# A decoder layer on eight cores: linear unit run inside the first norm with another sigmoid, roots as exp of logs, equal column blocks

**Profile.** How to read it: one execution, slowest core, us unless ns; L and a number is a source line. 1 busy time by engine, 2 the same in 40 slices (tenths; PEclk the granted TensorE clock), 3 DMA queues, 4 the chain that set the end, 5 groups by cost and what they waited for, 6 DMA issues and landing times.

```text
span 1693.4 us, 26990 instructions; the slowest of 8 cores (1667.0 to 1693.4 us)
## 1 busy us (share of the span) xinstructions
PE 1329.0 (78%) x9496; PEld 703.8 (42%) x9496; DVE 721.0 (43%) x1613; ACT 525.0 (31%) x1332; POOL 340.9 (20%) x511
## 2 busy tenths in 40 slices
PE   1288899946755687667988632999899999999997
PEld 1143455423433575453444510235444444444443
DVE  2523345312598744654702968027312222122237
ACT  3431234322466624312424944014211100111114
POOL 3010110132365434211000020030042510134100
PEclk9999899977865557758999965899899999999999
DMA  8510310024412155367300079850044520243204
GB/s 188 164 34 4 63 27 1 5 60 114 109 38 42 43 125 110 76 159 197 110 0 1 2 204 325 287 90 2 13 53 57 71 27 0 26 60 39 35 6 195
DMA packets 117378, 133.78 MB, mean 79 GB/s; under 512 B 25054, under 2 KB 93022, under 8 KB 117215
## 3 DMA queue, kind: packets, MB, share of 16 engines
q1 hardware_dynamic: 63679, 97.94, 19.1%
q0 software_dynamic: 53568, 34.12, 15.5%
HBM read 142.21 MB, written 16.43 MB: 94 GB/s over the span
## 4 chain that ended last, share of the span: by engine, by line
PE 64%; DMA 10%; DVE 9%; issue 6%; SPq 5%; ACT 4%; POOL 1%; DVEq 0%; POOLq 0%; ACTq 0%
PE ps L369 35%; PE ps L2281 10%; PE ps L370 5%; SPq L1378 4%; PE ps L2105 3%; DMA KV_as<-cmk 3%; DMA xin_b<-x_p 2%; PE ps L706 2%; PE ps L1591 1%; DMA ndel_s<-Sn_ds 1%; PE ps L1615 1%; DMA S_ds<-sdel 1%; DVE nxn_m L424 1%; DVE msm_at L1958 1%; DVE pbf_at L1986 1%
## 5 line engine op out<-in xcount | busy, mean ns | idle before, releaser
L2314 DVE TENSOR_TENSOR aT_f<-ps,sgf_f 128x512 bf16<-128x512 f32 (+1 forms) x110 | 62.7, 586 | 256.8 <-ACT sgf_f L2291 256.8
L2281 PE MATMUL ps<-wdn_f,aT_f 128*128 128x512 bf16 (+1 forms) x748 | 162.4, 379 | 3.0 <-DVE aT_f L2314 3.0
L2291 ACT ACTIVATE sgf_f<-ps 128x512 f32<-128x512 f32 (+1 forms) x110 | 54.2, 513 | 338.0 <-PE ps L370 337.9
L369 PE MATMUL ps<-h_f,wg_f 128*128 128x512 bf16 (+1 forms) x770 | 155.8, 339 | 1.8 <-DVE x_x L2323 0.9
L369 PE MATMUL ps<-h_f,wu_f 128*128 128x512 bf16 (+1 forms) x770 | 155.6, 339 | 0.0
L369 PE MATMUL ps<-hT_m,wsl_m 128*128 128x512 bf16 (+2 forms) x742 | 144.4, 332 | 4.2 <-DVE unews_b L655 4.2
L374 POOL DMA_DIRECT2D wg_f<-w_gate x96 | 51.0, 581 | 449.8 <-PE ps L370 322.0
L2281 PEld LDWEIGHTS ps<-wdn_f,aT_f 128*128 128x128 bf16 (+1 forms) x748 | 72.2, 97 | 92.3 <-issue 5.7
L441 PE MATMUL ps<-idb_m,nxn_m 128*128 128x128 bf16 (+1 forms) x424 | 39.2, 247 | 81.0 <-DVE nxn_m L424 57.4
L369 PEld LDWEIGHTS ps<-h_f,wg_f 128*128 128x128 bf16 x770 | 65.9, 98 | 75.9 <-issue 3.7
L369 PEld LDWEIGHTS ps<-h_f,wu_f 128*128 128x128 bf16 x770 | 66.1, 98 | 73.8 <-issue 2.0
(11 more groups left out here) (380 smaller groups left out, 2566.0 us busy)
## 6 DMA issues: line engine op xcount, KB each, us to landing
KV_as<-cmk SPq DMA_DIRECT2D x16, 1024.0 KB, 20.7
KV_as<-cmv SPq DMA_DIRECT2D x16, 1024.0 KB, 5.5
U_u<-upad_up SPq DMA_DIRECT2D x128, 65.8 KB, 2.0
xin_b<-x_p SPq DMA_DIRECT2D x16, 512.0 KB, 4.1
S_ds<-sdel SPq DMA_DIRECT2D x32, 256.0 KB, 3.8
xr_o<-x_p SPq DMA_DIRECT2D x16, 512.0 KB, 4.1
y_p<-x_x SPq DMA_DIRECT2D x16, 512.0 KB, 2.6
wsl_m<-w_in POOLq DMA_DIRECT2D x48, 128.0 KB, 8.6
```

Of the source, the lines that this page charges most:

```text
L369: pe.e.matmul(out, lhsT=lhs(kc), rhs=rhs(kc), start=(kc == 0), stop=False)
L2281: ins = pe.e.matmul(ps[r % 8][:n, :], lhsT=aT[:, k, t * 128:t * 128 + n], rhs=wdn[half][:, k, :], start=(k == 0), stop=(k == 10))
L2291: act.e.activation(out=sgf[q % 2][:, 0:n], in_=ps[(q % 4) * 2][:, 0:n], func=AF.Silu).then_inc(*up("act_f", "sg", q))
L2314: dve.e.tensor_tensor(out=aT[:, gi * 2 + cc, t0:t0 + n], in0=ps[(q % 4) * 2 + 1][:, 0:n], in1=sgf[q % 2][:, 0:n], op=ALU.mult).then_inc(*u ...
```

**Starting point.**

- median of 3 runs (lowest to highest): 1697.63 us (1696.31 to 1788.1)
- the profiled execution, its own time: 1694.93 us
- span of its slowest core (1667.0 to 1693.4 us over the cores): 1693.4 us
- TensorE busy with matmuls: 1329.0 us (78%)
- VectorE, ScalarE, GpSimd busy: 721.0, 525.0, 340.9 us
- 0 to 40 us: DMA share, TensorE busy: 0.89, 4.90 us
- 40 to 80 us: DMA share, TensorE busy: 0.46, 11.28 us
- 120 to 160 us: TensorE, VectorE, ScalarE busy: 37.20, 10.67, 7.26 us
- 1260 to 1640 us (feed-forward): TensorE busy: 376.08 us of 380

**Computes.**

```python
def rms_norm(x, g, eps=1e-6):
    xf = x.astype(jnp.float32)
    y = xf * lax.rsqrt(jnp.mean(xf * xf, axis=-1, keepdims=True) + eps)
    return (y * g.astype(jnp.float32)).astype(x.dtype)

def parallel_mixer(h, conv_buf, sc_buf, s0, w_in, conv_w, conv_b, conv_ln_g, conv_ln_b, sc_w, a_log, dt_bias,
                   dn_norm, w_out):
    bsz, seq, _ = h.shape
    p = h @ w_in
    u = p[..., O_GLU_A:O_GLU_B] * jax.nn.sigmoid(p[..., O_GLU_B:O_QKV])
    c, new_conv_buf = causal_depthwise_conv(u, conv_buf, conv_w)
    c = jax.nn.silu(layer_norm(c + conv_b, conv_ln_g, conv_ln_b))
    qkv, new_sc_buf = causal_depthwise_conv(p[..., O_QKV:O_Z], sc_buf, sc_w)
    ...
    o = rms_norm(o, dn_norm) * jax.nn.silu(z)
    d = o.reshape(bsz, seq, DN_V).astype(h.dtype)
    y = jnp.concatenate([c, d], axis=-1) @ w_out
    return y, new_conv_buf, new_sc_buf, s_new.astype(h.dtype)

...

def swiglu(h, w_gate, w_up, w_down):
    return (jax.nn.silu(h @ w_gate) * (h @ w_up)) @ w_down

def decoder_layer(x, conv_buf, sc_buf, s0, mem_k, mem_v, norm_mix, w_in, conv_w, conv_b, conv_ln_g, conv_ln_b,
                  sc_w, a_log, dt_bias, dn_norm, w_out, norm_mem_q, w_mq, w_mo, norm_ffn, w_gate, w_up, w_down):
    y, conv_buf, sc_buf, s = parallel_mixer(rms_norm(x, norm_mix), conv_buf, sc_buf, s0, w_in, conv_w, conv_b,
                                            conv_ln_g, conv_ln_b, sc_w, a_log, dt_bias, dn_norm, w_out)
    x = x + y
    x = x + memory_attend(rms_norm(x, norm_mem_q), mem_k, mem_v, w_mq, w_mo)
    x = x + swiglu(rms_norm(x, norm_ffn), w_gate, w_up, w_down)
    return x, conv_buf, sc_buf, s
```

**Patch.** The linear unit runs in the same loop as the norm, one unit of 128 rows by one block in each step, six steps behind the tile; the order is now block by block, and a block's units follow the tiles that it needs. The sigmoid is an exp on ScalarE, then an add and a reciprocal on VectorE. In all three norms that share the functions the reciprocal root is a log and an exp on ScalarE, and VectorE has no part in it. Row slots grow from three to six. The gates come after the linear unit, with a weight tile of their own, and the samples' convolution on VectorE after the gates. The query projection takes blocks of 512, 512, 347, 347 and 346 columns, the feed-forward's gate and up blocks of 413, 413, 413, 413 and 412.

```diff
     BLK = [(i * 512, 512) for i in range(4)] + [(T, NS)]
+    BLKM = [(0, 512), (512, 512), (1024, 347), (1371, 347), (1718, 346)]
+    BLKF = [(i * 413, 413) for i in range(4)] + [(1652, 412)]
...
-    xin = [B.t([128, 1024], F32, "xin%d" % i) for i in range(3)]
+    xin = [B.t([128, 1024], F32, "xin%d" % i) for i in range(6)]
...
     def norm_act(act, j0, src, ns, ready, dst, step, lags=(0, 1, 2)):
         L = len(ns)
+        ir = step - lags[1]
+        if 0 <= ir < L:
+            j, n = j0 + ir, ns[ir]
+            act.wait_ge(*on("act_n", "sq", j))
+            if j >= 3:
+                act.wait_ge(*on("dve_n", "xn", j - 3))
+            act.e.activation(out=nrs[j % 3][:n, 1:2], in_=nrs[j % 3][:n, 0:1], func=AF.Ln, scale=1.0 / 1024,
+                             bias=1e-6).then_inc(*up("act_n", "ln", j))
         i = step - lags[0]
         if 0 <= i < L:
             j, n = j0 + i, ns[i]
...
             if j >= 1:
                 act.wait_ge(*on("act_n", "sq", j - 1))
             if j >= 3:
-                act.wait_ge(*on("dve_n", "xn", j - 3))
+                act.wait_ge(*on("act_n", "ln", j - 3))
             act.e.activation(out=njunk[:n, :], in_=src(i), func=AF.Square,
                              accum_out=nrs[j % 3][:n, 0:1]).then_inc(*up("act_n", "sq", j))
-        i = step - lags[1]
-        if 0 <= i < L:
-            j, n = j0 + i, ns[i]
-            act.wait_ge(*on("dve_n", "ms", j))
-            act.e.activation(out=nrs[j % 3][:n, 2:3], in_=nrs[j % 3][:n, 1:2],
-                             func=AF.Sqrt).then_inc(*up("act_n", "sd", j))
+        if 0 <= ir < L:
+            j, n = j0 + ir, ns[ir]
+            act.wait_ge(*on("act_n", "ln", j))
+            act.e.activation(out=nrs[j % 3][:n, 3:4], in_=nrs[j % 3][:n, 1:2], func=AF.Exp,
+                             scale=-0.5).then_inc(*up("act_n", "rc", j))
         i = step - lags[2]
         if 0 <= i < L and (j0 + i) % 2 == 0:
             j, n = j0 + i, ns[i]
...
     def norm_dve(dve, j0, src, ns, ready, dst, gain, step, lags=(0, 1, 2)):
         L = len(ns)
-        i = step - lags[0]
-        if 0 <= i < L:
-            j, n = j0 + i, ns[i]
-            dve.wait_ge(*on("act_n", "sq", j))
-            dve.e.tensor_scalar(out=nrs[j % 3][:n, 1:2], in0=nrs[j % 3][:n, 0:1], scalar1=1.0 / 1024, scalar2=1e-6,
-                                op0=ALU.mult, op1=ALU.add).then_inc(*up("dve_n", "ms", j))
         i = step - lags[1]
         if 0 <= i < L:
             j, n = j0 + i, ns[i]
-            dve.wait_ge(*on("act_n", "sd", j))
-            dve.e.reciprocal(out=nrs[j % 3][:n, 3:4], in_=nrs[j % 3][:n, 2:3]).then_inc(*up("dve_n", "rc", j))
             if j >= 3:
                 dve.wait_ge(*on("pe_n", "tp", j - 3))
             ready(dve, i)
-            dve.wait_ge(*on("dve_n", "rc", j))
+            dve.wait_ge(*on("act_n", "rc", j))
             dve.e.scalar_tensor_tensor(out=nxn[j % 3][:n, :], in0=src(i), scalar=nrs[j % 3][:n, 3:4],
                                        in1=gain(i)[:n, :], op0=ALU.mult, op1=ALU.mult).then_inc(*up("dve_n", "xn", j))
         i = step - lags[2]
...
+            if t >= 6:
+                sp.wait_ge(*on("dve_n", "xn", t - 6))
             src = x_tile(t) if t < JM else mem[(t - JM) * 128:(t - JM + 1) * 128, :]
-            sp.e.dma_start(out=xin[t % 3][:N19[t], :], in_=src).then_inc(*up16("xin%d" % (t % 3), t))
-        sp.e.dma_start(out=prb[:, 0:8], in_=pr_d[:, PR_ALOG:PR_ALOG + 8]).then_inc(*up16("prb"))
-        for g4 in range(4):
-            sp.e.dma_start(out=cc_in[:, g4, :], in_=cconv[g4 * 120:(g4 + 1) * 120, :]).then_inc(*up16("cc"))
+            sp.e.dma_start(out=xin[t % 6][:N19[t], :], in_=src).then_inc(*up16("xin%d" % (t % 6), t))
+            if t == 7:
+                sp.e.dma_start(out=prb[:, 0:8], in_=pr_d[:, PR_ALOG:PR_ALOG + 8]).then_inc(*up16("prb"))
+                for g4 in range(4):
+                    sp.e.dma_start(out=cc_in[:, g4, :], in_=cconv[g4 * 120:(g4 + 1) * 120, :]).then_inc(*up16("cc"))
...
         load_w(pool, wsl[0], w_in, 0, 8, 0, 512, "w0", ("ua",))
         load_w(pool, wsl[1], w_in, 0, 8, 512, 512, "w1", ("ub",))
-        pool.wait_ge(*on("pe_g", "mms"))
+        load_w(pool, wga, w_in, 0, 8, 3072, 8, "wga", ())
         load_w(pool, wsl[2], w_in, 0, 8, 1024, 512, "w2", ("q",))
 
     def pe_gates(pe):
-        pe.wait_ge(*on("w2", "g"))
+        pe.wait_ge(*on("wga"))
         normed(pe, J1 + 16)
+        pe.wait_ge(*on("dve_u", "u", NU - 1))
         for t in range(NT):
             ins = mm8(pe, ps[2][:, t * 8:t * 8 + 8], lambda kc: hT[:, kc, t * 128:(t + 1) * 128],
-                      lambda kc: wsl[2][:, kc, 0:8])
+                      lambda kc: wga[:, kc, :])
         ins.then_inc(*up("pe_g", "mm"))
         for half in range(2):
...
+    def glu_unit(g):
+        bi, c = g // 4, g % 4
+        return bi, c, BLK[bi][0], BLK[bi][1], 2 + (g % 2) * 2
...
+    def pe_glu(pe, g):
+        bi, c, t0, n, b = glu_unit(g)
+        if g == 0:
+            pe.wait_ge(*on("w0", "ua"))
+            pe.wait_ge(*on("w1", "ub"))
+        normed(pe, min(bi * 4 + 3, 16))
+        if g >= 2:
+            pe.wait_ge(*on("dve_u", "u", g - 2))
+        mm8(pe, ps[b][:, 0:n], lambda kc: wsl[0][:, kc, c * 128:(c + 1) * 128], lambda kc: hT[:, kc, t0:t0 + n])
+        mm8(pe, ps[b + 1][:, 0:n], lambda kc: wsl[1][:, kc, c * 128:(c + 1) * 128],
+            lambda kc: hT[:, kc, t0:t0 + n]).then_inc(*up("pe_u", "glu", g))
+
+    def act_glu(act, g):
+        bi, c, t0, n, b = glu_unit(g)
+        act.wait_ge(*on("pe_u", "glu", g))
+        if g >= 2:
+            act.wait_ge(*on("dve_u", "u", g - 2))
+        act.e.activation(out=sig[g % 2][:, 0:n], in_=ps[b + 1][:, 0:n], func=AF.Exp, scale=-1.0).then_inc(
+            *up("act_u", "sig", g))
+
+    def dve_glu(dve, g):
+        bi, c, t0, n, b = glu_unit(g)
+        dve.wait_ge(*on("act_u", "sig", g))
+        dve.e.tensor_scalar(out=sig[g % 2][:, 0:n], in0=sig[g % 2][:, 0:n], scalar1=1.0, scalar2=None,
+                            op0=ALU.add).then_inc(*up("dve_u", "sig1", g))
+        dve.wait_ge(*on("dve_u", "sig1", g))
+        dve.e.reciprocal(out=sig[g % 2][:, 0:n], in_=sig[g % 2][:, 0:n]).then_inc(*up("dve_u", "sigr", g))
+        dve.wait_ge(*on("dve_u", "sigr", g))
+        if bi < 4:
+            ins = dve.e.tensor_tensor(out=upad[c][:, 30 + t0:30 + t0 + 512], in0=ps[b][:, 0:512],
+                                      in1=sig[g % 2][:, 0:512], op=ALU.mult)
+            if bi == 3:
+                ins.then_inc(*up("dve_u", "utail", c))
+                ins = dve.e.tensor_tensor(out=utail[:, c, 0:30], in0=ps[b][:, 482:512], in1=sig[g % 2][:, 482:512],
+                                          op=ALU.mult)
+        else:
+            ins = dve.e.tensor_tensor(out=unew_s[:, c, :], in0=ps[b][:, 0:NS], in1=sig[g % 2][:, 0:NS], op=ALU.mult)
+        ins.then_inc(*up("dve_u", "u", g))
+
+    NU = 20
+    LAGU = 6
+
+    def pe_front(pe):
+        for step in range(NU + LAGU):
+            if 0 <= step - 2 < 19:
+                norm_pe(pe, J1 + step - 2, N19[step - 2])
+            if step == 10:
+                pe_cc(pe)
+            if 0 <= step - LAGU < NU:
+                pe_glu(pe, step - LAGU)
+        pe_gates(pe)
+        pe.wait_ge(*on("dve_u", "u", NU - 1))
+        pe.wait_ge(*on("act_u", "cc", 15))
...
+            if step == 10:
+                for c in range(4):
+                    for g4 in range(4):
+                        k = c * 4 + g4
+                        act.wait_ge(*on("pe_u", "cc", k))
+                        act.e.activation(out=us[:, c, g4 * 4:(g4 + 1) * 4, 0:30],
+                                         in_=ps[6 + k % 2][:, 0:120].rearrange("p (s j) -> p s j", j=30),
+                                         func=AF.Copy).then_inc(*up("act_u", "cc", k))
+            if 0 <= step - LAGU < NU:
+                act_glu(act, step - LAGU)
+        act.wait_ge(*on("dve_u", "u", NU - 1))
         for c in range(4):
-            for g4 in range(4):
-                k = c * 4 + g4
-                act.wait_ge(*on("pe_u", "cc", k))
-                act.e.activation(out=us[:, c, g4 * 4:(g4 + 1) * 4, 0:30],
...
+        for step in range(NU + LAGU):
+            norm_dve(dve, J1, xin_src, N19, xin_ready, in_hT_mT, by_gam_gkv, step)
+            if 0 <= step - LAGU < NU:
+                dve_glu(dve, step - LAGU)
+        dve_gates(dve)
         for c in range(4):
...
     def h2_block(kc, bi):
-        if bi < 4:
-            return (h2a if bi < 2 else h2b)[:, kc, (bi % 2) * 512:(bi % 2 + 1) * 512]
-        return h2b[:, kc, 1024:1024 + NS]
+        t0, n = BLKM[bi]
+        return h2a[:, kc, t0:t0 + n] if bi < 2 else h2b[:, kc, t0 - 1024:t0 - 1024 + n]
...
-            for bi, (t0, n) in enumerate(BLK):
+            for bi, (t0, n) in enumerate(BLKM):
...
-                    for bi, (t0, n) in enumerate(BLK):
+                    for bi, (t0, n) in enumerate(BLKF):
...
```

(66 more changed lines are left out.)

**Forecast.** VectorE was to pace the overlapped first stage, with TensorE setting the path where equal blocks act. Gains of 8 + 5 + 6 + 1, or 20 us, less some for a partly slow clock, gave 1681 us, between 1662 and 1705 us.

**Outcome.** Run time went down by 0.79%.

The changed kernel takes 1686.44 us (median of 5 runs, 1681.95 to 1688.62) against 1697.63 us: a ratio of 0.9921, with a 95% interval of 0.9900 to 0.9942. The forecast was 1681 us, between 1662 and 1705 us. Some executions of every kernel here are slower, at a lower granted clock on some of the cores; medians are of all executions, ratios of the others alone, so the two can differ a little.

The account below looks back on a forecast made before the run.

Parts of the forecast that it names:

- largest term: First stage: overlapping norm and linear unit brings the barrier to about 160 us, some 8 us gained.
- 6 us for the query projection: Query projection: equal thirds remove about 0.8 us lost after the short block in each of eight column groups.
- 5 us for the feed-forward: Feed-forward: equal blocks avoid seven 16-column products taking 0.16 us instead of 0.05 us, 5 to 6 us over 44 units.
- 1 us for the roots: Norms' tails: roots as exp of logs save two hops, about 1 us.
- sum of 20 us: Whole kernel: gains of 8 + 5 + 6 + 1 us for first stage, feed-forward, query projection and roots.
- partly slow clock: Whole kernel: an unspecified part of the 20 us gain is taken off for a partly slow clock.
- The pace of the first stage: Overlapped first stage: VectorE sets the pace, at 4.5 us for each of 16 large units, where it cost 0.69 us.
- the start: Linear unit's first product: near 40 us, since weights and tiles fill the DMA engines to about then.
- A step: Overlapped first stage: about 6.4 us of VectorE work per step, above the 4 us TensorE needs at full clock.
- The rival: First stage: TensorE drops to half clock, steps take 8 us, stage ends near 185 us, time 1703 us; no chance given.
- the 21 us behind them: First stage after the sixteen steps: four small units (6 us), gates (8 us) and sample convolution (7 us) before the barrier.

**Why the prediction was right in the total, and where it was wrong.**

**The main cause.** The gain comes from the equal column blocks. With them alone the kernel before ran at a ratio of 0.9930 (0.9906 to 0.9954), and the changed kernel with the old blocks put back ran at 0.9995 (0.9967 to 1.0022); the whole change ran at 0.9921 (0.9900 to 0.9942). The rest of the change, the linear unit run inside the norm with another sigmoid and the other roots, earned nothing in the total that can be measured: by the profiled executions the first stage lost 3.3 us, and the tails of the two later norms gained 0.9 us each.

**The total was right in part by luck.** The changed kernel took 1686.44 us, 5.4 us above the forecast of 1681 us and inside a range that is 43 us wide. The forecast's largest term, 8 us for the first stage, had the wrong sign and was off by 11.3 us. The other three were near: 6 us for the query projection (6.2 measured), 5 us for the feed-forward (4.0) and 1 us for the roots (1.8). The four as measured add up to a gain of 8.7 us, and the medians of the time differ by 11.2 us; the rest isn't assigned to any stage. The forecast took some 3 us off its sum of 20 us for a partly slow clock. No such loss stands out: from the first transpose behind the first barrier to the z projection the changed kernel took 152.5 us, the kernel before 151.8 us, and 152.3 us with the new blocks alone.

**The query projection was priced well.** The prediction put 0.8 us on the gap behind the short block of each of the eight column groups, some 6 us in all, and expected equal thirds to close it. The projection went from 64.5 to 58.3 us. With the old blocks put back it took 64.1 us and showed a gap of 0.82 us again. The cause is that a block of 16 columns is over before ScalarE has read the bank that the block after it needs; a block of 347 columns is not.

**The feed-forward was priced a little high.** The prediction said 5 to 6 us, from the time that 16-column matmuls take beyond their columns. The two gate and up phases gained 4.0 us (318.4 to 314.4 us). A column group took eight products of 512 columns at 1.727 us and two of 16 in 0.39 us, 14.21 us; it takes ten at 1.40 us now, 0.21 us less for each of 22 groups, or 4.6 us. The mis-sized part is that a matmul's time was taken as proportional to its columns: 413/512 of 1.727/8 us would be 174.1 ns, and one takes 175 ns, which over 80 matmuls in each of 22 groups is 1.6 us of the difference. The Trainium skill, page VectorE: DVE Perf Modes, section The TRN2 errata, gives a matmul as the larger of 60 cycles and 6 cycles plus its columns at 2.4 GHz, by estimate 25 ns for 16 columns, 175 ns for 413 and 216 ns for 512. The trace agrees: 0.39 us for sixteen of 16 columns, 1.40 us for eight of 413, and 1.727 us for eight of 512.

**The pace of the first stage was right.** The prediction said that VectorE would set it, with a reciprocal of 3.4 us, an add of 0.4 us and a product of 0.69 us in each large unit. They took 3.353, 0.421 and 0.692 us. With the add and the reciprocal left out, the next stage started 33.9 us earlier and TensorE was busy for 39.99 us of a stretch of 40 us. So the overlap by itself is worth 30.6 us (139.8 us against 170.4 us before), and the add and the reciprocal take 33.9 us back: 16 x 3.77 = 60 us of new work on VectorE, which then sets the pace, where TensorE would.

**The end of the first stage was wrong.** The prediction let the stage gain 8 us; it lost 3.3 us (the work behind the barrier starts at 173.7 us instead of 170.4 us, median over the cores). Three terms failed; their sizes are those of the slowest core. First, the start: it was put near 40 us, and the first product started at 44.1 us, because the weights landed at 43.8 us with the DMA engines busy throughout (a share of 0.98 in the first 40 us). Fewer row slots didn't help: with three of them the weights landed at 33.5 us, but a tile landed at 42.2 us and the start was 45.4 us. Second, no time was given for the way from the first product to VectorE: seven matmuls took 3.15 us instead of 1.51 us at full clock, and the first add started at 50.5 us, 6.4 us after the product. Third, the sum had no price for the 16 transposes of the convolution rows, which moved into step 10 as a block. Each waits for ScalarE's copy of the last but one before it, and VectorE stood idle for 7.3 us; spread over 16 steps, they let the next stage start 5.9 us earlier. These three make 17.8 us.

Some 8 us came back elsewhere. A step was put at 6.4 us, but its own terms, with half of a copy of 0.68 us, make 6.1 us, and steps took 5.8 and 6.4 us in turn: without the idle 7.3 us the 16 units took 94.8 us, where the forecast had 98.6 us. The four small units took 4.0 us instead of 6 us, the gates 5.9 us instead of 8 us, and the convolution about the 7 us given. So the first load behind the barrier started at 169.5 us, where the forecast had 160 us.

**The roots gained a little more than forecast.** Exp of a log was to save about 1 us in the tails of the later norms. Such a tail runs from the last product ahead of the norm to the first product that needs all of its tiles. Ahead of the query projection it fell from 7.3 to 6.4 us, ahead of the feed-forward from 7.3 to 6.4 us (medians over the cores). With the new blocks alone both stayed at 7.3 us, and with the old blocks put back in the changed kernel both were 6.4 us, so the blocks have no part in it. On the slowest cores, the last product ahead and the first behind, first of the kernel before, then of the changed one (start us, us, engine, line, what):

```profile
843.91 0.38 PE L370 MATMUL ps<-wo_o,dTs_m 128*16 128x512 bf16 x1
851.58 1.44 PE L369 MATMUL ps<-h2a_o,wq_mq 128*128 128x512 bf16 x3 [0.58 <-DVE h2b_mq L432]
```

```profile
847.40 0.38 PE L373 MATMUL ps<-wo_o,dTs_m 128*16 128x512 bf16 x1
854.51 1.06 PE L372 MATMUL ps<-h2a_o,wq_mq 128*128 128x512 bf16 x2 [0.96 <-DVE h2b_mq L434]
```

On these two cores the tail takes 7.3 and 6.7 us. The whole second norm, from its first to its last transpose, took 58 us before and after, for it runs beside the products of the output projection.

**The rival didn't come.** A half clock of TensorE was to make every step 8 us long. The granted clock fell in places (0.95 from 80 to 120 us, 0.84 from 120 to 160 us), but TensorE was busy only 27.58 and 26.30 us of these stretches of 40 us, and the reciprocal held the chain. The rival's own figures, 40 us, sixteen steps of 8 us and the 21 us behind them, add up to 189 us and not to some 185 us.

**What to carry to other kernels.**

When two stages are overlapped, add up each engine's work for one step first: the sum of the busiest one, and not the idle time that goes away, is what the overlap can give. Changing a function so that no table has to be switched can move its cost to an engine that had none to spare; here 3.77 us in each of 16 units took back all of the 31 us that the overlap is worth without them. Column blocks should be of one size where PSUM banks are few, for a short block leaves no time to empty the bank that the next needs; here that cost 0.82 us in each of eight groups.

**What the runs showed of the hardware.**

A VectorE reciprocal of f32 takes about 6.3 ns per element of a partition (553 ns for 64, 3353 ns for 512), beside 421 ns for an add of 512: eight times as much.

The changed kernel loads one function table on ScalarE in the whole first stage (1283 ns, before the first square), where the kernel before loads three: before the first square, for the gates' exps and for the sigmoid. The Trainium skill, page ScalarE: Activation LUTs, section Table sets: the hidden batching unit, states that one table set holds both exp and ln, and the trace agrees: square, log, exp and copy alternate for 19 tiles and 20 units without another load. This frees ScalarE, but ScalarE wasn't what the stage waited for.

TensorE's moving data may start at an odd column and be 413 columns wide at almost no loss: in the feed-forward eight matmuls on blocks that start at columns 413 or 1239 take 1.407 us, and 1.400 us on blocks of the same width that start at 0 or 826 (medians of 44 products on the slowest core; the other cores agree to 2 ns).
